# A block's feed-forward products: two up elements of a quad stay in PSUM for the product, and four activation sums for two pairs of token blocks move from GpSimd to VectorE

**Profile.** How to read it: one execution, slowest core, us unless ns; L and a number is a source line. 1 busy time by engine, 2 the same in 40 slices (tenths; PEclk the granted TensorE clock), 3 DMA queues, 4 the chain that set the end, 5 groups by cost and what they waited for, 6 DMA issues and landing times.

```text
span 952.9 us, 18197 instructions; the slowest of 8 cores (944.3 to 952.9 us)
## 1 busy us (share of the span) xinstructions
PE 918.9 (96%) x5750; PEld 527.7 (55%) x5750; DVE 681.8 (72%) x1161; ACT 451.5 (47%) x869; POOL 148.7 (16%) x155
## 2 busy tenths in 40 slices
PE   4898999999999999999999998999999999999996
PEld 4465555555454555544445567666666666444453
DVE  5787698465787867545457788888878887587774
ACT  4896665566848486423344472333333332223222
POOL 2000000000000000030000807444444430000000
PEclk9899999999999999999999999999999999999998
DMA  8995214307000044403656653222222254554412
GB/s 204 227 232 148 83 61 71 63 1 134 1 1 1 2 89 89 89 2 100 165 155 139 158 123 85 46 45 46 46 45 46 45 87 77 149 177 141 141 59 78
DMA packets 40229, 86.99 MB, mean 91 GB/s; under 512 B 13504, under 2 KB 21376, under 8 KB 38208
## 3 DMA queue, kind: packets, MB, share of 16 engines
q0 software_dynamic: 7344, 33.03, 19.8%
q1 hardware_dynamic: 32784, 52.72, 18.1%
HBM read 100.02 MB, written 16.12 MB: 122 GB/s over the span
## 4 chain that ended last, share of the span: by engine, by line
PE 93%; DMA 2%; ACT 1%; issue 1%; SPq 1%; POOL 0%; DVE 0%; ACTq 0%; DVEq 0%; POOLq 0%
PE pf L512 28%; PE pf L1461 27%; PE pf L1773 10%; PE pf L520 9%; PE pf L1245 6%; PE pf L1644 4%; PE pf L818 3%; PE pf L661 2%; DMA ring<-wall 2%; PE pf L426 1%; DMA ring<-xall 1%; PE pf L559 1%; PE pf L1097 0%; PE pf L764 0%; PE pf L1099 0%
## 5 line engine op out<-in xcount | busy, mean ns | idle before, releaser
L512 PE MATMUL pf<-hT_sb,ring 128*128 128x512 bf16 (+1 forms) x1024 | 230.9, 371 | 0.0
L512 PEld LDWEIGHTS pf<-hT_sb,ring 128*128 128x128 bf16 x1024 | 98.5, 98 | 103.5 <-issue 0.5
L1461 PE MATMUL pf<-hT_sb,ring 128*128 128x216 bf16 (+2 forms) x864 | 132.7, 304 | 2.5 <-DVE arena_sb L1511 2.5
L4950 POOL DMA_DIRECT2D ring<-wall x51 | 28.6, 563 | 537.8 <-PE pf L512 221.3
L1461 PEld LDWEIGHTS pf<-hT_sb,ring 128*128 128x128 bf16 x864 | 83.3, 98 | 40.5 <-issue 3.0
L1461 PE MATMUL pf<-ring 128*128 128x512 bf16 (+2 forms) x480 | 79.0, 305 | 2.4 <-ACT hT_sb L1341 1.3
L512 PE MATMUL pf<-arena_sb,ring 128*128 128x512 bf16 (+1 forms) x256 | 62.6, 371 | 0.0
L1245 PE MATMUL pf<-ring,arena_sb 128*128 128x512 bf16 (+1 forms) x256 | 60.0, 379 | 0.0
L1461 PEld LDWEIGHTS pf<-ring 128*128 128x128 bf16 x480 | 46.5, 99 | 23.6 <-issue 2.8
L520 PE MATMUL pf<-ring,hT_sb 128*128 128x512 bf16 (+1 forms) x256 | 58.7, 379 | 0.0
L1203 ACT ACTIVATE arena_sb<-pf 128x512 f32<-128x512 f32 (+1 forms) x44 | 25.4, 577 | 55.5 <-PE pf L512 51.6
(11 more groups left out here) (274 smaller groups left out, 1656.1 us busy)
## 6 DMA issues: line engine op xcount, KB each, us to landing
ring<-wall POOLq DMA_DIRECT2D x15, 1024.0 KB, 10.4
ring<-xall SPq DMA_DIRECT2D x26, 512.0 KB, 5.9
ring<-wall POOLq DMA_DIRECT2D x26, 512.0 KB, 7.0
arena_sb<-xall SPq DMA_DIRECT2D x12, 512.0 KB
x1spill<-arena_sb SPq DMA_DIRECT2D x12, 512.0 KB
arena_sb<-x1spill SPq DMA_DIRECT2D x12, 256.0 KB, 3.9
out<-arena_sb SPq DMA_DIRECT2D x12, 256.0 KB, 2.4
ring<-wall POOLq DMA_DIRECT2D x8, 256.0 KB, 9.1
```

What stands on the lines that cost most here:

```text
L512: i = E.e.matmul(v, lhsT=ring[:, o:o + 128], rhs=rhs[:, c, :], start=(c == 0), stop=(c == kc - 1))
L1461: i = E.e.matmul(v, lhsT=lhs[:, c * 128:(c + 1) * 128], rhs=rhs[:, c, :], start=(first and c == 0), stop=(c == 3), skip_group_check=True)
L4950: E.e.dma_start(out=self.mem["ring"][s][:, q * z:(q + 1) * z], in_=self.mem["w"][i][:, q * z:(q + 1) * z]).then_inc(self.s(f"w{s}_{q}").up ...
```

**Timings so far.**

| | before |
|---|---|
| time, median of 3 runs | 954.88 us (954.47 to 955.07) |
| the profiled execution | 954.46 us |
| its span, slowest core (core 7) | 952.9 us |
| spans of cores 0 to 7 | 947.1, 949.8, 950.0, 952.7, 951.3, 949.5, 944.3, 952.9 us |
| TensorE (PE) busy on core 7 | 918.9 us, 96% |
| VectorE (DVE) busy | 681.8 us, 72% |
| ScalarE (ACT) busy | 451.5 us, 47% |
| GpSimd (POOL) busy | 148.7 us, 16% |
| from 605 to 810 us: PE, DVE busy | 205.00 us, 167.14 us |
| the seven products of the quads (L1461) on core 7 | first start 525.2 us, last 806.1 us |

**Reference program.**

```python
def swiglu(h, w_gate, w_up, w_down):
    return (jax.nn.silu(h @ w_gate) * (h @ w_up)) @ w_down

def reference(x, ...):                      # x: (4, 4096, 1024), float32
    ...
        h = rmsnorm(x, norm_mix_g[l])
        proj = h @ w_in[l]
        y_a = hgrn2_mixer(q_raw, f_raw, i_raw, g_raw, lb_all[l], hg_norm_g[l]) @ w_branch_a[l]
        y_b = short_conv_mixer(c_gate, b_gate, xb, conv_w[l]) @ w_branch_b[l]
        merged = jax.nn.sigmoid(gate_a) * y_a + jax.nn.sigmoid(gate_b) * y_b
        x = x + merged @ w_out[l]
        h2 = rmsnorm(x, norm_ffn_g[l])
        x = x + swiglu(h2, w_ffn_gate[l], w_ffn_up[l], w_ffn_down[l])
    return rmsnorm(x, norm_final_g)         # D_FF = 2816
```

**Modification.**

- The second (up, g = 1) element of "12" and "21" is summed in place: VectorE adds the temporary to the bank and writes the bank. The product with the gate element reads it there, and it is this product, and not the sum, that gives the bank back.
- The sums T1 to T4 for x = 1 and x = 2 stand in VectorE's list; GpSimd no longer makes them.
- The written lists of the first six quads (even and odd) have another order, other places of D, T2, silu and sums, and other bank numbers. The loops for the other 27 quads are as they were.

The diff, with the lists cut to part of the odd program's (the even program's lists are edited in the same manner):

```diff
--- before.py
+++ after.py
@@ -1396,9 +1396,6 @@
     def dve_T(self, E, x, k):
         self.sum_T(E, x, k)
 
-    def pool_T(self, E, x, k):
-        self.sum_T(E, x, k)
-
     def tfree(self, E, x):
 
         lb = self.NB - 1
@@ -1508,6 +1505,10 @@
             E.wait_ge(self.s("fu2"), (p, x, g))
             E.wait_ge(self.s("ft15"), (p, x, g))
         E.wait_ge(self.full(key), ("P", p, x, g, r))
+        if nm in ("12", "21") and g == 1:
+            v = self.ps(key)[:, 0:n]
+            E.e.tensor_tensor(out=v, in0=v, in1=self.temp(p, x, arg, g), op=ALU.add).then_inc(self.s(done).up((p, x, 1)), 1)
+            return
         i = E.e.tensor_tensor(out=self.temp(p, x, out, g), in0=self.ps(key)[:, 0:n], in1=self.temp(p, x, arg, g), op=ALU.add)
         if nm in ("12", "21"):
             i.then_inc(self.evac(key).h, 1)
@@ -1518,16 +1519,16 @@
 
     def m_wait(self, E, p, x, w):
 
-        if w == "11":
-            key = ("a", p, x, 1)
+        if w == "22":
+            E.wait_ge(self.s("fm"), (p, x, w))
+        else:
+            key = (self.FROM[w][1], p, x, 1)
             E.wait_ge(self.evac(key), key)
-        else:
-            E.wait_ge(self.s("fm"), (p, x, w))
 
     def c_wait(self, E, p, x, g, w):
 
-        if w == "22":
-            E.wait_ge(self.s("fc22"), (p, x, g))
+        if w == "22" or g == 1:
+            E.wait_ge(self.s(f"fc{w}"), (p, x, g))
         else:
             key = (self.FROM[w][1], p, x, g)
             E.wait_ge(self.evac(key), key)
@@ -1563,12 +1564,13 @@
         else:
             E.wait_ge(self.s("fsil"), (p, x, w))
             self.c_wait(E, p, x, 1, w)
-            u = self.temp(p, x, nm, 1)
+            uk = (self.FROM[w][1], p, x, 1)
+            u = self.temp(p, x, nm, 1) if w == "22" else self.ps(uk)[:, 0:n]
         i = E.e.tensor_tensor(out=self.act_of[p, x, w], in0=g, in1=u, op=ALU.mult)
-        if w == "11":
+        if w == "22":
+            i.then_inc(self.s("fm").up((p, x, w)), 1)
+        else:
             i.then_inc(self.evac(uk).h, 1)
-        else:
-            i.then_inc(self.s("fm").up((p, x, w)), 1)
 
 
 
...
@@ -3925,50 +3935,50 @@
         self.pe_P(E, 0, 0, 0, 3)
         self.pe_P(E, 0, 0, 1, 3)
         self.pe_D(E, 13, 1, 7)
+        self.pe_D(E, 14, 0, 5)
         self.pe_P(E, 0, 0, 0, 4)
         self.pe_P(E, 0, 0, 1, 4)
-        self.pe_P(E, 0, 1, 0, 1, 5)
-        self.pe_P(E, 0, 1, 1, 1, 0)
-        self.pe_P(E, 0, 1, 0, 6, 3)
-        self.pe_P(E, 0, 1, 1, 6, 1)
-        self.pe_D(E, 14, 0, 4)
-        self.pe_P(E, 0, 1, 0, 5, 7)
-        self.pe_P(E, 0, 1, 1, 5, 2)
+        self.pe_P(E, 0, 1, 0, 1, 0)
+        self.pe_P(E, 0, 1, 1, 1, 3)
+        self.pe_P(E, 0, 1, 0, 6, 1)
+        self.pe_P(E, 0, 1, 1, 6, 7)
+        self.pe_P(E, 0, 1, 0, 5, 2)
+        self.pe_P(E, 0, 1, 1, 5, 4)
         self.pe_P(E, 0, 1, 0, 2)
         self.pe_P(E, 0, 1, 1, 2)
+        self.pe_P(E, 0, 1, 0, 7)
         self.pe_D(E, 14, 1, 6)
-        self.pe_T2(E, 12, 4)
-        self.pe_T2(E, 13, 5)
-        self.pe_P(E, 0, 1, 0, 7)
         self.pe_P(E, 0, 1, 1, 7)
         self.pe_P(E, 0, 1, 0, 3)
+        self.pe_T2(E, 12, 5)
         self.pe_P(E, 0, 1, 1, 3)
+        self.pe_D(E, 15, 0, 0)
+        self.pe_T2(E, 13, 3)
         self.pe_P(E, 0, 1, 0, 4)
         self.pe_P(E, 0, 1, 1, 4)
-        self.pe_D(E, 15, 0, 0)
-        self.pe_D(E, 15, 1, 4)
+        self.pe_D(E, 15, 1, 5)
         self.pe_P(E, 1, 0, 0, 1, 6)
-        self.pe_P(E, 1, 0, 1, 1, 5)
-        self.pe_P(E, 1, 0, 0, 6, 7)
-        self.pe_P(E, 1, 0, 1, 6, 2)
-        self.pe_P(E, 1, 0, 0, 5, 3)
-        self.pe_P(E, 1, 0, 1, 5, 1)
+        self.pe_P(E, 1, 0, 1, 1, 2)
+        self.pe_P(E, 1, 0, 0, 6, 3)
+        self.pe_P(E, 1, 0, 1, 6, 1)
+        self.pe_P(E, 1, 0, 0, 5, 0)
+        self.pe_P(E, 1, 0, 1, 5, 4)
         self.pe_P(E, 1, 0, 0, 2)
         self.pe_P(E, 1, 0, 1, 2)
         self.pe_P(E, 1, 0, 0, 7)
-        self.pe_T2(E, 14, 0)
+        self.pe_T2(E, 14, 7)
         self.pe_P(E, 1, 0, 1, 7)
-        self.pe_T2(E, 15, 4)
+        self.pe_T2(E, 15, 5)
         self.pe_P(E, 1, 0, 0, 3)
         self.pe_P(E, 1, 0, 1, 3)
         self.pe_P(E, 1, 0, 0, 4)
         self.pe_P(E, 1, 0, 1, 4)
         self.pe_P(E, 0, 2, 0, 1, 6)
-        self.pe_P(E, 0, 2, 1, 1, 5)
-        self.pe_P(E, 0, 2, 0, 6, 0)
-        self.pe_P(E, 0, 2, 1, 6, 4)
-        self.pe_P(E, 0, 2, 0, 5, 3)
-        self.pe_P(E, 0, 2, 1, 5, 1)
+        self.pe_P(E, 0, 2, 1, 1, 2)
+        self.pe_P(E, 0, 2, 0, 6, 7)
+        self.pe_P(E, 0, 2, 1, 6, 5)
+        self.pe_P(E, 0, 2, 0, 5, 0)
+        self.pe_P(E, 0, 2, 1, 5, 3)
         self.pe_P(E, 0, 2, 0, 2)
         self.pe_P(E, 0, 2, 1, 2)
         self.pe_P(E, 0, 2, 0, 7)
...
@@ -4836,13 +4846,17 @@
         self.dve_D(E, 12, 1)
         self.dve_sum(E, 0, 0, 0, 't15')
         self.dve_sum(E, 0, 0, 1, 't15')
+        self.dve_T(E, 1, 1)
         self.dve_D(E, 13, 0)
+        self.dve_T(E, 1, 2)
+        self.dve_T(E, 1, 3)
+        self.dve_T(E, 1, 4)
         self.dve_mul(E, 0, 0, '11')
         self.dve_sum(E, 0, 0, 0, '22')
         self.dve_sum(E, 0, 0, 1, '22')
         self.dve_sum(E, 0, 0, 0, '12')
+        self.dve_sum(E, 0, 0, 1, '12')
         self.dve_mul(E, 0, 0, '22')
...
@@ -4878,8 +4892,12 @@
         self.dve_sum(E, 1, 0, 0, '22')
         self.dve_sum(E, 1, 0, 1, '22')
         self.dve_sum(E, 1, 0, 0, '12')
+        self.dve_T(E, 2, 1)
+        self.dve_sum(E, 1, 0, 1, '12')
+        self.dve_T(E, 2, 2)
+        self.dve_T(E, 2, 3)
+        self.dve_T(E, 2, 4)
         self.dve_mul(E, 1, 0, '22')
-        self.dve_sum(E, 1, 0, 1, '12')
         self.dve_sum(E, 1, 0, 0, '21')
         self.dve_sum(E, 1, 0, 1, '21')
         self.dve_mul(E, 1, 0, '12')
...
@@ -4985,13 +5003,9 @@
         for g in range(2):
             for k in (1, 2, 3, 4):
                 self.pool_S(E, 1, g, k)
-        for k in (1, 2, 3, 4):
-            self.pool_T(E, 1, k)
         for key in (("D", self.NT - 1, 0), ("D", self.NT - 1, 1)):
             E.wait_ge(self.full(key), key)
         self.pool_load(E, 17)
-        for k in (1, 2, 3, 4):
-            self.pool_T(E, 2, k)
         for p in range(2, 11):
             for g in range(2):
                 for k in (1, 2, 3, 4):
...
```

More of the change, by code:

```diff
@@ L2482, in pe_even @@
         self.pe_P(E, 0, 0, 1, 2)
-        self.pe_D(E, 15, 0, 6)
         self.pe_P(E, 0, 0, 0, 7)
+        self.pe_D(E, 15, 0, 5)
         self.pe_P(E, 0, 0, 1, 7)
+        self.pe_D(E, 15, 1, 6)
         self.pe_P(E, 0, 0, 0, 3)
         self.pe_P(E, 0, 0, 1, 3)
-        self.pe_D(E, 15, 1, 7)
+        self.pe_D(E, 16, 0, 7)
         self.pe_P(E, 0, 0, 0, 4)
@@ L2491, in pe_even @@
         self.pe_P(E, 0, 1, 0, 1, 1)
-        self.pe_P(E, 0, 1, 1, 1, 0)
-        self.pe_D(E, 16, 0, 5)
-        self.pe_P(E, 0, 1, 0, 6, 4)
-        self.pe_P(E, 0, 1, 1, 6, 6)
-        self.pe_P(E, 0, 1, 0, 5, 7)
-        self.pe_P(E, 0, 1, 1, 5, 2)
+        self.pe_P(E, 0, 1, 1, 1, 6)
+        self.pe_P(E, 0, 1, 0, 6, 3)
+        self.pe_P(E, 0, 1, 1, 6, 2)
+        self.pe_P(E, 0, 1, 0, 5, 0)
+        self.pe_P(E, 0, 1, 1, 5, 7)
+        self.pe_D(E, 16, 1, 4)
         self.pe_P(E, 0, 1, 0, 2)
+        self.pe_T2(E, 14, 5)
         self.pe_P(E, 0, 1, 1, 2)
-        self.pe_D(E, 16, 1, 3)
-        self.pe_T2(E, 14, 1)
-        self.pe_T2(E, 15, 5)
         self.pe_P(E, 0, 1, 0, 7)
         self.pe_P(E, 0, 1, 1, 7)
+        self.pe_T2(E, 15, 1)
         self.pe_P(E, 0, 1, 0, 3)
@@ L2508, in pe_even @@
         self.pe_P(E, 0, 1, 1, 4)
-        self.pe_P(E, 1, 0, 0, 1, 5)
-        self.pe_P(E, 1, 0, 1, 1, 7)
-        self.pe_P(E, 1, 0, 0, 6, 4)
+        self.pe_P(E, 1, 0, 0, 1, 6)
+        self.pe_P(E, 1, 0, 1, 1, 3)
+        self.pe_P(E, 1, 0, 0, 6, 7)
+        self.pe_P(E, 1, 0, 1, 6, 2)
+        self.pe_P(E, 1, 0, 0, 5, 4)
+        self.pe_P(E, 1, 0, 1, 5, 5)
+        self.pe_P(E, 1, 0, 0, 2)
         self.pe_T2(E, 16, 1)
[L2513 to L2516, removed]
         self.pe_P(E, 1, 0, 1, 2)
@@ L2523, in pe_even @@
         self.pe_P(E, 1, 0, 1, 4)
[L2524 to L2529, removed]
+        self.pe_P(E, 0, 2, 0, 1, 0)
+        self.pe_P(E, 0, 2, 1, 1, 6)
+        self.pe_P(E, 0, 2, 0, 6, 3)
+        self.pe_P(E, 0, 2, 1, 6, 1)
+        self.pe_P(E, 0, 2, 0, 5, 4)
+        self.pe_P(E, 0, 2, 1, 5, 7)
         self.pe_P(E, 0, 2, 0, 2)
@@ L2537, in pe_even @@
         self.pe_P(E, 0, 2, 1, 4)
[L2538 to L2543, removed]
+        self.pe_P(E, 1, 1, 0, 1, 5)
+        self.pe_P(E, 1, 1, 1, 1, 2)
+        self.pe_P(E, 1, 1, 0, 6, 0)
+        self.pe_P(E, 1, 1, 1, 6, 6)
+        self.pe_P(E, 1, 1, 0, 5, 4)
+        self.pe_P(E, 1, 1, 1, 5, 3)
         self.pe_P(E, 1, 1, 0, 2)
@@ L2551, in pe_even @@
         self.pe_P(E, 1, 1, 1, 4)
[L2552 to L2557, removed]
+        self.pe_P(E, 1, 2, 0, 1, 7)
+        self.pe_P(E, 1, 2, 1, 1, 1)
+        self.pe_P(E, 1, 2, 0, 6, 5)
+        self.pe_P(E, 1, 2, 1, 6, 2)
+        self.pe_P(E, 1, 2, 0, 5, 4)
```

(69 more changed lines are left out.)

**Outcome.** The kernel now needs 1.8% more time.

| | before | after |
|---|---|---|
| time, median | 954.98 us (954.47 to 956.59) | 973.17 us (970.96 to 973.21) |
| ratio | | 1.0182, 95% interval 1.0163 to 1.0201 |
| spans, odd cores 1, 3, 5, 7 | 949.8, 952.7, 949.5, 952.9 us | 970.9, 971.6, 969.4, 968.2 us |
| spans, even cores 0, 2, 4, 6 | 947.1, 950.0, 951.3, 944.3 us | 962.8, 967.5, 964.0, 964.5 us |
| core 3: first matmul of the quads | 524.4 us | 526.4 us |

The kernel became 1.8% slower. Every time in this document is a median of undisturbed executions; those of some experiments that ran 6 to 19% longer, with one die at a lower granted clock, are left out. Its span grew by 18.9 us: 20.6 come from the 27 quads of the loop and -4.4 from the first six; the stage began 2.0 us later, and 0.7 us came behind the quads.

What follows compares the result with a forecast made beforehand. TensorE was taken to bound the feed-forward stage, busy for all 205 us from 605 to 810 us. The forecast was 954.9 + 16.6 (loop stalls) - 3 (transition), about 968 us, range 959 to 976.

Steps and rivals of the forecast that it cites:

- The mechanism: Last 27 quads: the bank now held until the "21" product makes TensorE wait at the next quad's product 5; slower 0.92.
- Which bank: Last 27 quads, banks rotating by eight: the next quad's product 5 of half 1 claims the second "21" element's bank.
- Why the product is late: Last 27 quads: VectorE's order is unchanged, so the "21" product comes behind both "u2" sums of the next quad.
- The number of waits: Loop: stalls for 27 quads, counted as nine times the 1.85 us of three quads.
- The size of one: Loop, three quads: TensorE misses 0.61, 0.54 and 0.88 us; the 27 quads together lose 16.6 us.
- product 5's old start: Three timeline quads: without the overlapping tail, product 5 of half 1 began near 662.58, 670.22 and 680.18 us.
- The allowance for a relieved VectorE: Loop: stalls take the queue off VectorE, so three quads count 1.85 us instead of 2.0.
- the 2.0 us of three quads: Loop: sum of 0.61, 0.54 and 0.88 us between product 5's earlier start and the "21" product's end.
- The first six quads: Reordered transition, 575 to 585 us: the change gives back 3 us of TensorE's lost time.
- the named loss: Transition between 575 and 585 us: TensorE lost 3.0 us, its granted clock there 0.83.

**Why the prediction was right, and what it mis-sized.**

The mechanism, its place and the direction were forecast rightly: 968 us, in a range of 959 to 976, against 973.2 measured and 955.0 before. The loss in the loop came out 4 us larger than forecast.

The main cause: in the last 27 quads of the loop, the bank of the second "21" element is given back by the "21" product instead of by its sum, and the next quad's product 5 of half 1 (`r = 5`, `g = 1`) claims this bank before that product has run. TensorE, busy without a gap there before, waited 26 times, 16.5 us in all on the slowest core, and these quads grew from 210.4 to 231.0 us. With nothing but other bank numbers in the loop, the elements still in PSUM and VectorE's list untouched, they took 210.4 us again, and the kernel 951.2 us instead of 973.2.

- **Which bank.** The prediction worked out from the rotation by eight that only the bank of "21", half 1, is claimed too early. That held: with "21" alone put back to SBUF and "12" left in PSUM, the kernel took 952.3 us, as with both put back (952.0 us).
- **Why the product is late.** The prediction said that it stands behind both "u2" sums of the next quad. That held: with the product moved in front of the second of them, 18 waits with 6.2 us were left on core 3, and the kernel took 961.3 us.
- **The number of waits.** 27 were counted, 26 were there. The loop starts with no product left over: the "21" product of the quad before it already stands in the written list, so the first border on this core has no wait. That cost the forecast next to nothing, by chance: four of the nine waits at the 256-wide quads were longer than the others, 0.92 to 1.14 us instead of 0.86, about as much in all as the missing one.
- **The size of one.** The 27 waits were put at 16.6 us; the quads grew by 20.6 us. This is the term that was mis-sized: the step took the time from the product 5's old start to the end of the "21" product and stopped there. The traces show 0.14 to 0.15 us from that end to the next matmul; 26 times 0.14 is 3.6 us, which is most of the 4.0 us missing.
- **The allowance for a relieved VectorE.** The forecast cut the 2.0 us of three quads to 1.85 because the waits should take VectorE's queue away. They didn't: at the border from 512 to 256 wide, the one of the three where VectorE had a queue before, the first "u2" sum still starts just when the product "12" ends (683.81 after 683.79 us). What did shorten one of the three waits is a cheaper "21" product, 0.37 us instead of 0.52 for 216 columns. That is the same 0.15 us, so the amount was right by luck. With it and the hand-over the three waits come out: 2.0 - 0.15 + 3 x 0.14 is 2.3 us, and they cost 0.53 + 1.02 + 0.76 = 2.3 us.
- **How a wait costs more than the profile's idle time.** 26 waits of 16.5 us made 20.6 us. A group's modelled time runs 0.16 us into the next one's; a wait hides as much before it counts as idle, and 26 x 0.16 = 4.2 us is the rest. The kernel with the "21" product one place earlier bears this out: its 18 waits of 6.2 us made the 27 quads 9.0 us longer, and 6.2 + 18 x 0.16 is 9.1.
- **The first six quads.** They were to give back 3 us, the whole of what TensorE lost on core 7 between 575 and 585 us, at a granted clock of 0.83. The size held: on the odd cores they became 3.0 to 4.4 us shorter, and with this part alone the kernel took 952.0 us against 954.9. The reading of it did not hold in full. On core 3, TensorE's waits at the products fell there from 5.9 to 3.0 us: the 2.5 us wait for a sum, the main part of that loss, became one of 0.8 us, and a 1.1 us wait for an activation sum on GpSimd ahead of it is gone. So only a part of the named loss came back, and other waits brought the rest; that the 3 us were right is in part luck. Which of the moved sums, the order and the bank numbers did it was not tried apart.
- **The clock in them.** The 0.83 is a mean of the two levels, 2.4 and 1.2 GHz, and stood on cores 3 and 7 alone. It came just behind the 2.5 us wait, on core 7 after 1.1 us of matmuls: on core 3 the twelve matmuls of 216 columns after it took 2.32 us, and 1.27 at the full clock on core 1, behind the same wait. It isn't shown that the change brought the clock back. With only the loop's part of the change, the first six quads and their 2.5 us wait are as before, and all four odd cores kept the full clock there. Cores 1 and 5, at the full clock before and after, gained 3.0 and 3.1 us; what cores 3 and 7 gained beyond that (4.4 and 3.6 us) goes along with the clock.
- **The sum.** With the measured sizes it is 955.0 + 20.6 - 2.9 = 972.7 us, against 973.2 measured.

The Trainium skill, Perfetto Trace Analysis, section Optimization Strategy, says that a gap that keeps recurring on the engine which should be saturated can mean that there isn't enough SBUF or PSUM for the next tile. This trace agrees as far as the gap goes (26 times, up to 1.1 us, on a TensorE that had none there) and adds that it need not be the amount: the eight banks were enough, with 951.2 us, once the numbers left the held one out.

**What to carry to other kernels.**

When the reader that frees a buffer is moved later, look for who claims this very buffer next, and at what place in the releasing engine's list the new release stands; on a saturated engine the difference, with the hand-over, is paid at every turn of the loop. A rotation that was free before is no longer so if one buffer is held longer than the others: give the next turn the buffers in the order in which they come free, and the held one a turn's rest. Time saved on an engine that isn't the bottleneck (VectorE's 4 us in the loop) does not show in the kernel's time.

**What the runs showed of the hardware.**

- A release costs more than the work before it: from the end of VectorE's product to the start of the matmul that waited for it the traces show 0.14 to 0.15 us, whatever the width (512, 256 and 216 columns).
- VectorE's operations didn't become dearer with PSUM as operand or target: the sum of 512 f32 columns took 0.69 us into SBUF and 0.69 to 0.70 us in place in PSUM, and a product of 512 columns 0.68 us with the up element in either. In the kernel before, products of 216 columns with both operands in SBUF took between 0.37 and 0.65 us: in seven of the loop's nine quads of this width "12" took 0.65 and "21" 0.52 us. With the up element in PSUM all of them took 0.37 to 0.38 us. What made the long ones long was not examined. The Trainium skill, Perfetto Trace Analysis, section Optimizing Scalar/DVE Operations, states for this engine a data-access overhead per instruction of about 60 ns on SBUF and 125 ns on PSUM. No run here shows such a difference for these operations.
- The activation sums of 1,024 and 864 bf16 columns took 2.0 to 2.2 us on GpSimd and 0.64 to 1.02 us on VectorE (means over both widths, core 3), so their move cost VectorE 5.9 us where it took 16.9 us from GpSimd.
